# Experts' loops one round short, the last four blocks written out, and the tail in halves

**Trace summary.** The page is one execution under the profiler, slowest core; times in us unless marked ns, Lnnn a source line. Parts: engine busy times, 40 slices in busy tenths (PEclk is TensorE's granted clock), DMA queues, the critical chain, the costliest instruction groups (busy, mean ns, idle before and its releaser), DMA issues.

```text
span 1770.6 us, 28627 instructions
## 1 busy us (share of the span) xinstructions
PE 1702.1 (96%) x11122; PEld 1334.1 (75%) x11122; DVE 922.7 (52%) x1620; ACT 694.9 (39%) x1259; POOL 55.7 (3%) x48
## 2 busy tenths in 40 slices
PE   7998999999989999999999999999999999999997
PEld 5777999987769999977889898898545454545453
DVE  4966666439757665467756688765221212121212
ACT  2236444321265443354653377733222222222222
POOL 0001000000010000004120000000000000000000
PEclk9999999999999999998999999998999999999999
DMA  7534444535434555532412343355699999999993
GB/s 284 198 137 151 159 180 175 190 143 224 156 143 163 181 182 188 190 134 102 131 55 97 118 143 130 127 186 238 258 418 422 422 422 422 422 422 422 422 422 148
DMA packets 63957, 404.05 MB, mean 228 GB/s; under 512 B 13056, under 2 KB 14592, under 8 KB 15232
## 3 DMA queue, kind: packets, MB, share of 16 engines
q1 hardware_dynamic: 63440, 401.34, 58.4%
q10 hardware_dynamic: 432, 1.51, 0.2%
HBM read 401.39 MB, written 1.44 MB: 228 GB/s over the span
## 4 chain that ended last, share of the span: by engine, by line
PE 84%; DVE 10%; ACT 4%; issue 1%; DMA 0%; SPq 0%; DVEq 0%; ACTq 0%
PE ps L866 24%; PE ps L1459 20%; PE ps L1006 10%; PE ps L668 6%; PE ps L1432 4%; PE ps L1449 4%; DVE big L2268 2%; DVE inv L2503 2%; PE ps L1339 1%; DVE wlo L2681 1%; PE ps L1371 1%; PE ps L690 1%; PE ps L1400 1%; ACT wb L1884 1%; PE ps L1350 1%
## 5 line engine op out<-in xcount | busy, mean ns | idle before, releaser
L2331 DVE TENSOR_TENSOR wlo<-ring,whi 128x2048 fp32r<-128x2048 f32 x76 | 174.2, 2292 | 111.6 <-ACT whi L1658 111.5
L866 PE MATMUL ps<-hg_hi,wlo 128*128 128x272 f32 (+1 forms) x672 | 191.7, 285 | 0.0
L866 PE MATMUL ps<-hg_hi,whi 128*128 128x272 f32 (+1 forms) x672 | 191.3, 285 | 0.0
L866 PE MATMUL ps<-hn_lo,whi 128*128 128x272 f32 (+1 forms) x672 | 191.1, 284 | 0.0
L1459 PE MATMUL ps<-big 128*64 128x512 f32 x816 | 181.8, 595 | 0.7 <-ACT big L2164 0.7
L1459 PE MATMUL ps<-ring,big 128*64 128x512 f32 x816 | 181.7, 594 | 0.0
L1658 ACT ACTIVATE whi<-ring 128x2048 fp32r<-128x2048 f32 x76 | 144.9, 1906 | 75.3 <-PE ps L866 75.1
L668 PE MATMUL ps<-hn,ring 128*128 128x272 f32 x640 | 156.0, 399 | 9.3 <-DVE hn L2239 5.9
L668 PEld LDWEIGHTS ps<-hn,ring 128*128 128x128 f32 x640 | 120.7, 192 | 40.1 <-issue 16.9
L1459 PEld LDWEIGHTS ps<-big 128*64 128x64 f32 x816 | 57.4, 137 | 107.0 <-issue 106.6
L1459 PEld LDWEIGHTS ps<-ring,big 128*64 128x64 f32 x816 | 57.1, 137 | 107.1 <-issue 106.8
(11 more groups left out here) (455 smaller groups left out, 3572.0 us busy)
## 6 DMA issues: line engine op xcount, KB each, us to landing
ring<-in_stream SPq DMA_DIRECT2D x277, 1024.0 KB, 5.0
big<-in_stream SPq DMA_DIRECT2D x102, 1024.0 KB, 12.7
h<-in_xT SPq DMA_DIRECT2D x1, 1088.0 KB, 5.0
out_xT<-h SPq DMA_DIRECT2D x1, 1024.0 KB, 4.7
big<-in_consts ACTq DMA_DIRECT2D x1, 896.0 KB, 4.9
cst<-in_consts SPq DMA_DIRECT2D x1, 576.0 KB, 6.0
big<-in_consts ACTq DMA_DIRECT2D x1, 326.5 KB, 3.3
from_blocks<-big SPq DMA_DIRECT2D x1, 256.0 KB, 2.0
```

Source lines behind the costliest of these rows:

```text
L866: m = mm(out, a[:, at_:at_ + P], b[:, kept], start=first and i == 0, stop=last and i == 2)
L2331: v.tensor_tensor(wlo[j][:, :], ring[:, j, :], whi[d % 3][:, :], ALU.subtract).then_inc(wlo_ready, 1)
```

**Old kernel.**

- time, median of 3 runs: 1772.79 us
- the profiled execution: its own time / its span: 1772.44 us / 1770.6 us
- TensorE (PE) busy over the span: 96%
- share of the chain that ended last: PE, DVE, ACT: 84%, 10%, 4%
- 1710 to 1730 us: PE busy, DMA: 20.00 of 20 us, 422 GB/s
- 1740 to 1750 us: PE busy, DMA: 10.00 of 10 us, 8 GB/s
- 1760 us to the end: PE busy, DVE busy: 2.59 us, 4.52 us

**Reference program.**

```python
def moe_ffn(h, w_router, router_bias, w_gate, w_up, w_down, ws_gate, ws_up, ws_down):
    ...                                   # scores; top 8 of 64 experts in 4 of 8 groups -> combine (T, E)
    def block(args):
        hb, cb = args
        a = jnp.einsum('td,edf->tef', hb, w_gate)
        u = jnp.einsum('td,edf->tef', hb, w_up)
        return jnp.einsum('tef,efd->td', jax.nn.silu(a) * u * cb[..., None], w_down)
    routed = lax.map(block, (ht.reshape(T // tb, tb, D), combine.reshape(T // tb, tb, N_EXPERTS))).reshape(T, D)
    shared = (jax.nn.silu(ht @ ws_gate) * (ht @ ws_up)) @ ws_down
    return (routed + shared).reshape(B, S, D)

# in the block:
    x = x + gt2 * moe_ffn(h2, ...)
```

**Patch.** Both loops together run one round less, and the last round is written out behind them, without the gather and the turning of places for a next round; in its second pair the fourth quarter of the scatter moves behind the transposes. The last scatter is ordered by halves of the columns, each with a wait of its own; the copies out of PSUM, the transposes and the store go by halves too. Three semaphores are merged into two others or renamed.

```diff
@@ SyncE, the store
-            sp.wait_ge(x_ready, 24)
-            sp.dma_start(out, x).then_inc(out_done, 16)
-            sp.wait_ge(out_done, 16)
+            for half in range(2):
+                sp.wait_ge(x_ready, 20 + 4 * half)
+                sp.dma_start(out[:, 4 * half:4 * half + 4, :], x[:, 4 * half:4 * half + 4, :]).then_inc(out_done, 16)
+            sp.wait_ge(out_done, 32)
@@ TensorE, in pair_of_blocks
-                if q == 1:
+                ahead = q == 1 and not last
+                if ahead:
                     pe.wait_ge(place_ready, 2 * quad + 4)
                     gather(0)
                 pe.wait_ge(ylo_ready, 2 * p + 2)
-                scatter(1 - q, range(4 if q else 3))
+                scatter(1 - q, range(4 if ahead else 3))
...
-                if q == 0:
-                    scatter(1, [3])
+                if not ahead:
+                    scatter(1 - q, [3])
                 else:
                     gather(1)
...
-                turn_places(1 - q)
+                if not (last and q):
+                    turn_places(1 - q)
@@ TensorE, the loops and the tail
-            with pe.Fori(0, EXPERTS // 4) as t_:
+            LONE = EXPERTS // 4 - 1
+            with pe.Fori(0, LONE) as t_:
                 for q in range(2):
                     pair_of_blocks(t_, q, t_)
             pe.wait_ge(count_ready, 2)
             quads_n = pe.value_load(lint[0:1, NOV:NOV + 1], min_val=1, max_val=NOV // 4 - 1)
             with pe.Fori(0, quads_n) as t_:
                 for q in range(2):
-                    pair_of_blocks(EXPERTS // 4 + t_, q, EXPERTS // 4 + t_)
-            pe.wait_ge(ylo_ready, EXPERTS + 4 * quads_n + 2)
-            scatter(1, last=True)
-
-            pe.wait_ge(acc_out, 4)
+                    pair_of_blocks(LONE + t_, q, LONE + t_)
+            for q in range(2):
+                pair_of_blocks(LONE + quads_n, q, LONE + quads_n, last=True)
+            for half in range(2):
+                pe.wait_ge(ylo_ready, EXPERTS + 4 * quads_n + half + 1)
+                scatter(1, (half, 2 + half), last=True)
+
             for k in range(DC):
+                if k % 4 == 0:
+                    pe.wait_ge(acc_out, k // 4 + 1)
+                    pe.wait_ge(acc_out2, k // 4 + 1)
                 for t in range(2):
                     m = nc.tensor.transpose(...)
@@ ScalarE (the loops and pair_on_act change alike)
             for g in range(2):
-                act.wait_ge(acc_full, g + 1)
+                act.wait_ge(acc_full, 2 * g + 1)
                 f(acc_sb[:, 0, g * 512:(g + 1) * 512], ps[:, 4 + g, :], ACT.Copy).then_inc(acc_out, 1)
@@ VectorE (the loops change alike; the last round builds no places)
-            for g in range(2, 4):
-                dve.wait_ge(acc_full, g + 1)
-                v.tensor_copy(acc_sb[:, 1, (g - 2) * 512:(g - 1) * 512], ps[:, 4 + g, :]).then_inc(acc_out, 1)
+            for g in range(2):
+                dve.wait_ge(acc_full, 2 * g + 2)
+                v.tensor_copy(acc_sb[:, 1, g * 512:(g + 1) * 512], ps[:, 6 + g, :]).then_inc(acc_out2, 1)
```

More of the change, by code:

```diff
@@ L441, in build @@
         comb_ready = sem("comb_ready")
-        ct_full = sem("ct_full")
         ct_out = sem("ct_out")
@@ L453, in build @@
         count_ready = sem("count_ready")
-        rank_full = sem("rank_full")
         ring2_full = [sem(f"ring2_full{j}") for j in range(RING)]
@@ L468, in build @@
         acc_out = sem("acc_out")
+        acc_out2 = sem("acc_out2")
         y_full = sem("y_full")
@@ L1407, in _ @@
             mm(ps[:, 2, 320:384], cst3[:, KR0 + P:KR0 + 2 * P], sel[0], start=True, stop=False)
-            mm(ps[:, 2, 320:384], cst3[:, KR1 + P:KR1 + 2 * P], sel[1], start=False, stop=True).then_inc(rank_full, 1)
+            mm(ps[:, 2, 320:384], cst3[:, KR1 + P:KR1 + 2 * P], sel[1], start=False, stop=True).then_inc(route_full, 1)
             for t in range(2):
@@ L1412, in _ @@
                 m = nc.tensor.transpose(ps[0:EXPERTS, 6, T + t * P:T + (t + 1) * P], sel[t], ident)
-            m.then_inc(ct_full, 1)
+            m.then_inc(route_full, 1)
             for t in range(2):
@@ L1460, in two_blocks, with pair_of_blocks @@
                 return m
-            def pair_of_blocks(quad, q, turn2):
+            def pair_of_blocks(quad, q, turn2, last=False):
                 p = 2 * quad + q
@@ L2157, in _ @@
             f(esil, ps[:, 0, :], ACT.Silu).then_inc(sh_silu, 1)
-            act.wait_ge(ct_full, 1)
+            act.wait_ge(route_full, 2)
             f(combT[0:EXPERTS, :], ps[0:EXPERTS, 6, 0:T], ACT.Copy).then_inc(ct_out, 1)
@@ L2172, in places_out, with pair_on_act @@
                 m.then_inc(t_out, 1)
-            def pair_on_act(quad, q):
+            def pair_on_act(quad, q, last=False):
                 p = 2 * quad + q
@@ L2177, in pair_on_act @@
                 f(gsil, ps[:, 0, 0:T], ACT.Silu).then_inc(blk_silu, 1)
-                if q == 1:
+                if q == 1 and not last:
                     tokens_out(quad + 1, 0)
@@ L2181, in pair_on_act @@
                 f(hT[:, :, :].rearrange("p a b -> p (a b)"), ps[:, 2, 0:2 * P], ACT.Copy).then_inc(thi_ready, 1)
-                if q == 1:
+                if q == 1 and not last:
                     for i in range(1, 4):
                         tokens_out(quad + 1, i)
-                places_out(p + 1, 1 - q)
+                if not (last and q):
+                    places_out(p + 1, 1 - q)
                 act.wait_ge(d_half, p + 1)
@@ L2193, in _ @@
             places_out(0, 0)
-            with act.Fori(0, EXPERTS // 4) as t:
+            with act.Fori(0, EXPERTS // 4 - 1) as t:
                 for q in range(2):
@@ L2200, in _ @@
                 for q in range(2):
-                    pair_on_act(EXPERTS // 4 + t, q)
+                    pair_on_act(EXPERTS // 4 - 1 + t, q)
+            for q in range(2):
+                pair_on_act(EXPERTS // 4 - 1 + quads_n, q, last=True)
             for g in range(2):
-                act.wait_ge(acc_full, g + 1)
+                act.wait_ge(acc_full, 2 * g + 1)
                 f(acc_sb[:, 0, g * 512:(g + 1) * 512], ps[:, 4 + g, :], ACT.Copy).then_inc(acc_out, 1)
@@ L2925, in _ @@
             weight_pieces(0, EXPERTS)
-            dve.wait_ge(rank_full, 1)
+            dve.wait_ge(route_full, 1)
             sel2 = rt[:, 10, :].rearrange("p (t e) -> p t e", t=2)
@@ L2939, in _ @@
             dve.wait_ge(route_ready, 1)
-            dve.wait_ge(route_full, 1)
+            dve.wait_ge(route_full, 3)
             link(v.tensor_copy(base[X, 0:1], ps[X, 2, 0:1]))
@@ L2947, in _ @@
             v.scalar_tensor_tensor(posT[X, :], ps[X, 3, 0:T], cpos[X, 0:1], sel_T[X, :], ALU.add, ALU.mult).then_inc(route_ready, 1)
-            dve.wait_ge(route_full, 2)
+            dve.wait_ge(route_full, 4)
             v.tensor_scalar(lint[0:1, 0:NOV], ps[0:1, 3, 4 * NOV:5 * NOV], float(RB0), None, ALU.add).then_inc(count_ready, 1)
@@ L2955, in _, with pair_on_dve @@
             weight_pieces(EXPERTS, NCOL)
-            def pair_on_dve(quad, q):
+            def pair_on_dve(quad, q, last=False):
                 p = 2 * quad + q
@@ L2960, in pair_on_dve @@
                 v.scalar_tensor_tensor(hidt, gsil, wsc[:, q:q + 1], ps[:, 0, T:2 * T], ALU.mult, ALU.mult).then_inc(blk_hid, 1)
-                if q == 0:
+                if q == 0 and not last:
                     dve.wait_ge(t_full, p + 2)
@@ L2967, in pair_on_dve @@
                     v.tensor_tensor(ylo[:, o], ps[:, 3 - half, :], yhi[:, o], ALU.subtract).then_inc(ylo_ready, 1)
-            with dve.Fori(0, EXPERTS // 4) as t:
+            with dve.Fori(0, EXPERTS // 4 - 1) as t:
                 for q in range(2):
@@ L2975, in _ @@
                 for q in range(2):
-                    pair_on_dve(EXPERTS // 4 + t, q)
-            for g in range(2, 4):
-                dve.wait_ge(acc_full, g + 1)
-                v.tensor_copy(acc_sb[:, 1, (g - 2) * 512:(g - 1) * 512], ps[:, 4 + g, :]).then_inc(acc_out, 1)
+                    pair_on_dve(EXPERTS // 4 - 1 + t, q)
+            for q in range(2):
+                pair_on_dve(EXPERTS // 4 - 1 + quads_n, q, last=True)
+            for g in range(2):
+                dve.wait_ge(acc_full, 2 * g + 2)
+                v.tensor_copy(acc_sb[:, 1, g * 512:(g + 1) * 512], ps[:, 6 + g, :]).then_inc(acc_out2, 1)
             for c in range(DC):
```

**Forecast.** TensorE, never waiting in the experts' loops, was taken as the bound, with a serial tail behind it. Gains of 4.1 + 1.9 + 1.2 = 7.2 us, less 0.4 us for a seam, gave 1766.0 us, range 1763.9 to 1769.3 us.

**After the run.** Run time stayed within half a per cent, down by 0.38%.

The changed kernel takes 1767.38 us (median of 18 runs, 1764.87 to 1770.59). The kernel before, run beside it, takes 1773.24 us (18 runs, 1771.3 to 1777.93). The ratio is 0.9962 with a 95% interval from 0.9953 to 0.9971: 6.7 us less, between 5.1 and 8.3 us. The two medians alone lie 5.9 us apart; the single runs of each kernel spread over some 6 us.

A forecast was written before the change was run, and what follows sets the result against it.

The forecast's parts named there:

- the gather for a round that doesn't exist: Last round's second pair, before its down products: removing 1.12 and 2.82 us of gather and about 0.16 us of turning places saves 4.1 us.
- so I expect no new wait: Last round's second pair: the scatter's fourth quarter, behind the transposes, covers ScalarE's copy of them as in the first pair.
- The seam: Between the loop and the written-out last round: a possible gap, for which 0.4 us was taken off the gain.
- the case feared: At the seam, fetching new instructions while weights saturate the DMA engines stops TensorE 10 us or more: about 1776 us; slower, chance 0.04.
- The tail in halves: Tail behind the last round: four scatter products run under the second half's copy and subtraction, so updates start 1.9 us earlier.
- The store in halves: Final 1 MB store, 4.7 us: with its first half issued 1.6 us ahead, 1.2 us is given back.
- about 2.5 us of pure transfer for 1 MB: Final store: transfer time estimated from 422 GB/s, from which the 1.2 us gain of the split store was taken.
- only half of the bytes follow the last update: Final store: with the first half issued 1.6 us ahead, just the other half remains after the last update, giving back 1.2 us.

**Why the prediction was right, and where a term was off.**

The forecast was 1766.0 us, a gain of 7.2 us in three terms, less 0.4 us for a seam, so 6.8 us. Measured: 1767.38 us, a ratio of 0.9962 [0.9953, 0.9971], which is 6.7 us, and 7.4 us between the two profiled spans.

- **The main cause: the gather for a round that doesn't exist.** The last round's second pair gathered tokens and turned places before its own down products, with TensorE never idle, so their time lay on the path. From the end of the gate and up products to the down products the profile shows 6.08 us before and 2.36 us after. With this part of the change alone that stage was 2.36 us too, and the kernel took 1768.48 us against 1773.08 us, a ratio of 0.9975. It is 3.7 of the 7.4 us.
- **Its size, forecast at 4.1 us, came out at 3.7 us.** The rows of the gather and of turning places do add up to 4.1 us, but the scatter that stays is dearer when its fourth quarter stands alone behind the transposes: 1.59 and 0.47 us in place of 1.83 us in one piece. That takes back 0.2 us; the first pair of each round, with 1.62 and 0.47 us, had shown it. And the step that the fourth quarter covers ScalarE's copy, "so I expect no new wait", missed by a little: a gap of 0.08 to 0.09 us stands before the down products in all three kernels without the gather, and none in those with it. In a first pair turning places (0.16 us) fills this moment. So about half of the time of turning places was not there to be won. The copy itself had ended 0.04 us before the gap began; what fills the gap was argued and not shown.
- **The seam, forecast at up to 0.4 us, and 10 us in the case feared, cost nothing.** With the last round written out and the gather kept, the kernel was as fast as before (ratio 1.0001, 0.9991 to 1.0011), and TensorE was busy for 10.00 us of every 10 us around the seam while the DMA engines moved 421 GB/s.
- **The tail in halves, forecast at 1.9 us, gave 1.9 us.** From the last down products to the first update 8.82 us became 6.93 us, and 6.92 us with the tail's halves alone. Half of the scatter ran while the second half was still being copied and subtracted, one of the two VectorE copies ran beside the scatter's other half, and the first transposes began before the last copy.
- **The store in halves, forecast at 1.2 us, gave 1.8 us. This is the term that was mis-sized.** The forecast took "about 2.5 us of pure transfer for 1 MB (an estimate from 422 GB/s)", the rate at which weights came in. The store ran at about 365 GB/s, so 512 KB fewer bytes are 1.4 us and not 1.2 us. The forecast also left out the issuing: it took the queue 0.40 us in place of 0.66 us. Together that is 1.7 of the 1.8 us (landing 2.9 us in place of 4.7 us). With the store's halves alone the stage from the first update to the end shrank from 8.34 to 6.55 us.
- **The step "only half of the bytes follow the last update" holds for halves and not as a rule.** With 768 KB and then 256 KB the last piece took 3.6 us to land, longer than the half's 2.9 us, and the stage grew from 6.52 to 7.29 us: the first piece was still moving. Halves work because the first one, issued about 1.6 us ahead, needs about 1.4 us of transfer.
- **The three parts add up by stages.** Taken one at a time they shorten their own stages by 3.7, 1.9 and 1.8 us and leave the others within 0.04 us. They lie one after another on the path that ends last. The times alone are too coarse to show it: with the short last round alone 4.4 us, with the tail's halves alone 1.8 us (ratio 0.9990, 0.9981 to 0.9999), with the store's halves alone 2.0 us (0.9989, 0.9978 to 0.9999), together 8.2 us against 6.7 us.
- **How much of the near hit was luck.** By the profile the forecast took the gain of the short round 0.4 us too high, took off 0.4 us for a seam that cost nothing, and took the store's gain 0.6 us too low. The first two errors cancel, and 6.8 us stand against 7.4 us. That the ratio's 6.7 us lies so near to 6.8 us is owed to the spread of single runs and not to the terms.
- **Why 6.7 us by the ratio and 7.4 us by the profile.** The spread goes with the mean granted clock of TensorE. Of the changed kernel's 18 runs, six at 0.985 have a median of 1765.3 us and seven at 0.982 one of 1770.2 us. Of 35 runs of the kernel before, taken beside the experiments, 21 at 0.985 have a median of 1772.4 us and three at 0.982 one of 1777.9 us. At equal clock the gain is 7.1 us (0.985) and 7.7 us (0.982), which agrees with the 7.4 us. How many runs of each kernel fall on the lower clock moves the ratio, whose interval, 5.1 to 8.3 us, holds all of these. Why a run gets the one or the other clock is open.

**What to carry to other kernels.**

A loop that prepares its next round does so in its last round too. Where the engine that bounds the kernel does this work ahead of the round's own results, write the last round out, and take the work's time from the chain, less what it covered (here 0.1 us) and what the rest loses by being split (0.2 us). In the tail behind a loop look for a wait that covers more than the next engine needs first: order the last work by that need, and give each half a semaphore wait of its own. When a last store is split, compare the time between the two issues with the transfer time of the earlier piece: here equal halves, 1.6 us apart with 1.4 us of transfer, were the best of the three ways tried, and a smaller last piece behind a larger first one was slower.

**What the runs showed of the hardware.**

- The loads of weights ran at 418 to 422 GB/s, the last store at about 365 GB/s. One store of 1 MB took 0.66 us to issue and landed after 4.7 us; one of 512 KB took 0.40 us and 2.9 us. The pieces of 768 and 256 KB took 0.39 to 0.41 us to issue as well.
- A store of 256 KB issued 0.8 us behind one of 768 KB landed 3.6 us after its issue, some 0.8 us behind the large one: in this queue the two pieces landed in order of issue.
- Going from the experts' loop to code written out behind the loops left no gap on TensorE (10.00 of 10 us busy), while the DMA engines moved 421 GB/s.
- The same kernel took about 5 us longer in runs whose mean granted clock was 0.982 and not 0.985 (1770.2 against 1765.3 us, medians of seven and six runs).
